# A hybrid decoder layer on eight cores: projections moved ahead of the bias rows, and the first two slabs interleaved

## The chip, the cores and the metric

One Trainium2 chip runs one program on its 8 cores, each with its own share of the tokens and no exchange between them. The metric is the device time of one execution, taken on the slowest of the 8 cores, in microseconds (us). An execution is a little longer than its span, which runs from the first to the last instruction.

## The reference

One inference step of one layer. `h = x @ w_in` (1024 input columns, 4096 output columns) is split eight ways into `qa, ka, va, ga, qb, fb, ib, gb`, 512 columns each. Two token mixers read them:

- attention with 8 heads of 64, over keys at distances 0, d, 2d, ... for three pairs (window, dilation): (128, 1), (512, 4), (2048, 16), merged by their softmax denominators. Each score gets a relative-position bias: a table of 32 buckets by 8 heads (`rel_bias`), looked up by the logarithmic bucket of the distance;
- a gated linear recurrence with 4 heads and a state of 128 x 128: `f = lb + (1 - lb) * sigmoid(fb)`, `S = diag(f) S + (1 - f) i^T`, `o = S^T q`, where `i` is `ib` and `q` is `silu(qb) / sqrt(128)`.

Both are gated by `silu` of `ga` and `gb`, concatenated, projected by `w_out`, added to the residual and layer-normalised. 2048 prompt tokens and 8 samples of 8 new tokens (with caches of 2048 keys) go through it. Everything is float32, and `lb` is a running sum of a softmax over `lb_param`.

## The kernel before, in words

A core owns 256 prompt tokens and one sample, but runs the recurrence over its whole past, a window of 2048 tokens in eight slabs of 256. For a slab `s`, TensorE makes four kinds of products, called groups and listed in order by `plan()` (L177):

- F(s, 0) and F(s, 1): the forget gates `fb` of the slab, two heads each: 48 products of 128x128 weights by 256 tokens (`columns`, L441);
- I(s, 0) and I(s, 1): the values `ib` of the slab, 24 products each of 128 tokens by 512 columns (`rows`, L453);
- two groups O(2s), O(2s + 1): one 128-column tile each of `qb, qa, ga, gb` for the core's own 264 tokens, 24 products each of width 264 (L476).

Every float32 operand is split in two fp32r parts, a rounded one and the rest, and three products are made of the parts. A piece (a quarter of a slab's tokens, a quarter of a weight) is loaded to a staging buffer by a transfer on SyncE's queue (SP, L1607), rounded by ScalarE (`round_piece`, L840), and its rest is formed by VectorE (`rest_of_piece`, L1068: staged minus rounded, two inputs in SBUF). Pieces go in one fixed order through all three engines; a piece's transfer is issued once the piece that last held its buffer is split (`staged`, L365: five buffers in turn for the first 15 pieces, then three). Before slab 0 come the `first` pieces: the slab's four token pieces `xw`, four weights `f`, the own tokens `xo`, the first own weight `o`, four weights `i`. Behind each group, ScalarE first evacuates it from PSUM (`evacuate`, L853; three banks in turn, so that group n + 3 waits for the evacuation of group n) and then rounds the pieces that `after` lists for it; VectorE forms their rests and then does the group's own work. For an F group of the past that is `decay` (L1096): gates, a scan along the tokens, a copy, the decayed keys. `turn_keys` (L495) transposes those keys on TensorE behind F(s + 1, 0), `keep_turned` (L918) evacuates them, and `add_state` (L504) multiplies them with the values behind O(2s + 2).

The bias comes first of all. A one-hot matrix `expand` (33 rows by 3526 columns, the last row for masks and `log n`) is loaded by ScalarE's queue, and `bias_rows` (L486) multiplies it with the table in seven float32 products of up to 512 columns, in two PSUM banks in turn; `keep_bias_rows` (L1088) copies each to `vec_sb` between two rests of pieces. GpSimd (POOL) then stores `vec_sb` to HBM (L1477), and ScalarE's first evacuation waits for this (L863), since `vec_sb` lies over the buffer `fb`. Later two transfers repeat the rows in HBM (L1482), and attention loads them far behind. GpSimd also multiplies each own tile by its sigmoid (`gate_own`, L1419), and before the second one ScalarE waits for the first (L876).

Before TensorE's loop over the groups stand these two lines, and before ScalarE's loop its rounding of all first pieces and an Exp for `lb` (`bounds`, L849, with VectorE's part at L1073):

```python
                bias_rows()
                pe.wait_ge(const, 16 * 5)
```

Behind the slabs come the keys and values, the owned part of the recurrence, attention, the cache of the sample and the output projection.

Of the kernel before, what the change touches and what calls it, by code (L numbers as in the profile page):

```python
# [16 lines left out]
F32 = mybir.dt.float32  # L17
F32R = mybir.dt.float32r
# [6 lines left out]
P = 128  # L25
# [55 lines left out]
BURST = RAW * (RAW + MORE)  # L81
# [9 lines left out]
def shape_constants():  # L91

    expand = np.zeros((BUCKETS + 1, NV), np.float32)
# [14 lines left out]
    for x in range(LD):  # L108
# [3 lines left out]
        if n:  # L112
            expand[buckets(np.array([dist]))[0], LT + x] = 1 / SCALE
            expand[BUCKETS, LT + x] = np.log(n) / SCALE
        else:
            expand[BUCKETS, LT + x] = NEG
# [60 lines left out]
def plan():  # L177
# [8 lines left out]
    first += [("xo", 0, p) for p in range(4)] + [("o", 0)] + [("i", k) for k in range(4)]  # L186
    for s in range(NSA):
# [29 lines left out]
def build(nc, a, o):  # L217
# [17 lines left out]
    with ExitStack() as whole:  # L235
# [9 lines left out]
        def overlay(side, *sets):  # L245

            made, room = [], 0
            for buffers in sets:
# [8 lines left out]
        lbp, lbs, ng_col, table = sb("lbp", [P, 2, HB]), sb("lbs", [P, 4, HB]), sb("ng_col", [P, 1]), sb("table", [BUCKETS + 1, HA])  # L257
# [16 lines left out]
        (vec_sb,), (fb, E, kd, khn, more), (kodd, kden) = overlay(  # L274
            "left",
            [("vec_sb", [HA, NV], F32)],
# [10 lines left out]
            qperm, kmask, stage, prob, probT, _, vd, v4, v16, bias, S0, khnS), (_, pt, mix, z, xt, lgb, lbb, wd, wexp, mn, dsum, st, mv, rstd) = overlay(  # L287
# [14 lines left out]
             ("dsum", [P, NBLK, HA], F32), ("st", [ROWS, 2, 6], F32), ("mv", [ROWS, 2], F32), ("rstd", [ROWS, 2], F32)])  # L302
# [13 lines left out]
        expand_sb = fdv[0:BUCKETS + 1, 0:NV]  # L316
# [4 lines left out]
        one_set, exp_landed, vec_product, vec_copied, vec_kept, repeated, e_set = sems(  # L321
            "b", "one_set", "exp_landed", "product", "copied", "kept", "repeated", "e_set")
# [86 lines left out]
        vec_parts = [(x, min(512, NV - x)) for x in range(0, NV, 512)]  # L409
        units = [(2 * g + x, c, b) for g in range(NG) for c, b in ((0, 0), (0, 1), (1, 0), (1, 1), (2, None)) for x in range(2)]  # L410
# [19 lines left out]
        with nc.Block() as block:  # L430
            @block.tensor
            def _(pe):
# [1279 lines left out]
```

## Time and profile before

| | |
|---|---|
| median of 3 runs | 563.39 us (563.07 to 566.47) |
| the profiled execution | 564.2 us |
| its span, slowest core (core 1) | 562.4 us |
| spans of the 8 cores | 549.5 to 562.4 us |
| TensorE busy, core 1 | 525.1 us, 93% of the span |
| VectorE, ScalarE, GpSimd busy | 232.7, 172.9, 94.2 us |
| loaded from and stored to HBM | 64.81 and 17.05 MB |

All times of a row count from the start of the core's span. In a timeline a row is a run of equal instructions: start, length, engine, line, and in brackets the idle time just before and what ended it. A product's length holds its pipelined part; the pace of a run is its length over its count. The granted clock is a share of 2.4 GHz: 1.00 is that, 0.50 is 1.2 GHz.

### The profile page before, as it was taken

What the parts mean: (1) busy time and instruction counts of PE and PEld (TensorE: products, weight loads), DVE (VectorE), ACT (ScalarE), POOL (GpSimd) and SP (SyncE); (2) the same over time, 40 slices, a digit from 0 to 9 for tenths busy, and PEclk for the clock granted to TensorE, in tenths of its full rate; (3) what the DMA queues carried; (4) which work ended last, traced back from release to release, by engine and by line L of the source; (5) the groups of instructions that cost most, each with busy time, mean ns of one, the idle gap of its engine ahead of it and who ended that gap; (6) DMA issues with size and microseconds to landing.
All of it is one profiled execution on the core that took longest, in us unless ns stands there. A gap on an engine that the chain in (4) does not pass through costs nothing.

```text
span 562.4 us, 9245 instructions; the slowest of 8 cores (549.5 to 562.4 us)
## 1 busy us (share of the span) xinstructions
PE 525.1 (93%) x3773; PEld 442.7 (79%) x3773; DVE 232.7 (41%) x519; ACT 172.9 (31%) x378; POOL 94.2 (17%) x118
## 2 busy tenths in 40 slices
PE   4979999999999999999999999998989999799792
PEld 0668989899999989898887789986869567587461
DVE  3755434424262522225485522202000565742756
ACT  3462222323232312235520223013212655553100
POOL 1000111000011101110010000002024922655012
PEclk9999999999999999999999999999998999958987
DMA  8853785212124554666521203007498683953701
GB/s 225 218 178 105 119 215 168 86 58 82 57 47 143 148 151 133 180 139 209 186 60 39 86 14 101 1 22 170 106 312 177 139 188 53 239 170 99 188 19 59
DMA packets 40834, 71.54 MB, mean 127 GB/s; under 512 B 9367, under 2 KB 24487, under 8 KB 40367
## 3 DMA queue, kind: packets, MB, share of 16 engines
q1 hardware_dynamic: 36412, 55.06, 35.1%
q0 software_dynamic: 3696, 15.29, 11.5%
q10 hardware_dynamic: 684, 0.60, 0.5%
q8 instruction: 30, 0.49, 0.4%
q14 instruction: 12, 0.10, 0.1%
HBM read 64.81 MB, written 17.05 MB: 146 GB/s over the span
## 4 chain that ended last, share of the span: by engine, by line
PE 77%; DMA 8%; DVE 7%; ACT 3%; issue 3%; SPq 1%; POOL 1%; DVEq 0%; ACTq 0%; POOLq 0%
PE banks L449 30%; PE banks L460 27%; DMA raw<-in_w_f 2%; PE banks L651 2%; PE banks L512 2%; PE banks L669 2%; DMA raw<-in_w_i 2%; PE banks L765 1%; PE banks L533 1%; DMA pt<-partials 1%; PE banks L632 1%; PE banks L672 1%; DMA raw<-in_x_kv 1%; PE banks L501 1%; DMA raw<-in_w_v 1%
## 5 line engine op out<-in xcount | busy, mean ns | idle before, releaser
L460 PE MATMUL banks<-W,X 128*128 128x512 f32 (+1 forms) x648 | 156.3, 399 | 3.5 <-ACT fb L869 3.5
L449 PE MATMUL banks<-X,W 128*128 128x256 f32 (+2 forms) x1248 | 158.8, 288 | 0.0
L449 PEld LDWEIGHTS banks<-X,W 128*128 128x128 f32 x1248 | 155.3, 192 | 2.2 <-issue 1.9
L460 PEld LDWEIGHTS banks<-W,X 128*128 128x128 f32 (+1 forms) x648 | 120.3, 188 | 32.9 <-ACT fb L869 3.7
L1071 DVE TENSOR_TENSOR X<-raw,X 128x512 fp32r<-128x512 f32 (+2 forms) x50 | 34.3, 702 | 130.6 <-ACT X L847 130.6
L449 PE MATMUL banks<-Xo,Wo 128*128 128x264 f32 x384 | 49.0, 283 | 0.0
L449 PEld LDWEIGHTS banks<-Xo,Wo 128*128 128x128 f32 x384 | 48.0, 188 | 0.7
L1071 DVE TENSOR_TENSOR Wo<-raw,Wo 128x1024 fp32r<-128x1024 f32 x16 | 19.6, 1222 | 51.3 <-ACT Wo L847 51.3
L847 ACT ACTIVATE X<-raw 128x512 fp32r<-128x512 f32 (+2 forms) x50 | 30.9, 636 | 23.4 <-DMA raw<-in_x_kv 14.0
L1228 DVE CUSTOM_DVE_ANT_0 prob<-banks,bias 128x384 f32<-128x384 f32 (+2 forms) x48 | 19.4, 419 | 39.1 <-PE banks L627 16.6
L964 ACT ACTIVATE prob<-prob,stage 128x384 f32<-128x384 f32 (+2 forms) x48 | 24.1, 501 | 29.9 <-DVE stage L1228 29.7
L882 ACT ACTIVATE fdv<-banks 128x512 f32<-128x512 f32 x16 | 9.6, 597 | 59.2 <-PE banks L460 59.2
L651 PE MATMUL banks<-ident,prob 128*128 128x128 f32 x96 | 21.1, 321 | 4.1 <-DVE probT L1237 3.8
L916 ACT ACTIVATE vst<-banks 128x512 f32<-128x512 f32 (+1 forms) x11 | 6.6, 597 | 58.8 <-PE banks L460 58.8
L651 PEld LDWEIGHTS banks<-ident,prob 128*128 128x128 f32 x96 | 11.7, 162 | 14.6 <-issue 9.7
L1071 DVE TENSOR_TENSOR W<-raw,W 128x1024 fp32r<-128x1024 f32 x14 | 17.0, 1221 | 14.4 <-ACT W L847 14.3
L1425 POOL TENSOR_TENSOR own_ga<-own_ga,sgm 128x264 f32<-128x264 f32 x4 | 3.0, 750 | 114.8 <-ACT own_ga L878 114.8
L869 ACT ACTIVATE fb<-banks 128x512 f32<-128x512 f32 x12 | 7.2, 597 | 48.1 <-PE banks L449 48.1
L1446 POOL DMA_DIRECT2D vrow<-vst x11 | 6.1, 557 | 92.1 <-ACT vst L916 92.1
L1461 POOL TENSOR_TENSOR wout<-raw,wout 128x1024 fp32r<-128x1024 f32 x8 | 19.2, 2418 | 10.6 <-ACT wout L976 10.6
L491 PE MATMUL banks<-fdv,table 33*8 33x512 f32 (+1 forms) x14 | 12.1, 1038 | 8.1 <-DMA table<-in_rel_bias 7.1
L1237 DVE COPY probT<-banks 128x256 f32<-128x256 f32 (+1 forms) x40 | 18.9, 473 | 1.7 <-PE banks L651 1.7
(218 smaller groups left out, 612.8 us busy)
## 6 DMA issues: line engine op xcount, KB each, us to landing
raw<-in_w_o SPq DMA_DIRECT2D x16, 512.0 KB, 5.6
raw<-in_x_win SPq DMA_DIRECT2D x26, 256.0 KB, 3.7
raw<-in_x_kv SPq DMA_DIRECT2D x16, 256.0 KB, 2.8
raw<-in_w_out SPq DMA_DIRECT2D x8, 512.0 KB, 4.5
out_vwin_s<-in_cache_v POOLq DMA_DIRECT2D x8, 510.0 KB, 7.0
vrow<-vst POOLq DMA_DIRECT2D x10, 256.0 KB, 2.4
raw<-in_w_f SPq DMA_DIRECT2D x4, 512.0 KB, 6.1
out_kwin_s<-in_cache_kT POOLq DMA_DIRECT2D x8, 256.0 KB, 5.4
```

Source lines behind the costliest of these rows:

```text
L449: mm = pe.matmul(out, w[wp][:, k], X[:, xp, k, c0:c0 + n], start=(k == 0 and m == 0), stop=(k == KD - 1 and m == 2))
L460: mm = pe.matmul(out, X[:, xp, k, c0:c0 + m], rows_of(wp, k), start=(k == 0 and n == 0), stop=(k == KD - 1 and n == 2))
L491: pe.matmul(banks[0:HA, 6 + n % 2, 0:w], table[:], expand_sb[:, x:x + w], start=True, stop=True).then_inc(vec_product, 1)
L512: mm = pe.matmul(banks[:, 5, c], khn[:, t, c], v[:, 2 * (s % 2) + t, c], start=(t == 0), stop=(t == 1))
L651: mm = pe.transpose(banks[:, 4 + n % 2, i * P:(i + 1) * P], prob[:, n % 4, i * P:(i + 1) * P], ident[:])
L669: mm = pe.matmul(o_ps[:, b], pT[:, i * P:(i + 1) * P], vd[:, g % 2, 2 * b + i, w], start=(i == 0), stop=(i == 2))
L847: nc.scalar.activation(hi, r, ACT.Copy).then_inc(hi_done, 1)
L964: ins = nc.scalar.activation(pr, pr, ACT.Exp, bias=to[:, DA + 1:DA + 2], scale=-1.0, accum_out=to[:, DA:DA + 1])
L1071: tt(lo, r, hi.bitcast(F32), ALU.subtract).then_inc(split_done, 1)
L1228: ins = nc.vector.tensor_tensor_reduce(prob[:, n % 4, cols], banks[:, 2 + n % 2, cols], bias[:, g % 2, x, c0:c0 + w], -SCALE, 3e38, ALU.ad ...
L1237: nc.vector.tensor_copy(probT[:, n % 4, 0:w], banks[:, 4 + n % 2, 0:w]).then_inc(pt_done, 1)
L1461: ptt(wout[:, k, 1], raw[:, n % RAW], wout[:, k, 0].bitcast(F32), ALU.subtract).then_inc(wo_lo, 1)
```

## The change

The order of the first groups is written out by hand: F, F, O, F, F, O, I, I, O, I, I, O for slabs 0 and 1, so that both use a weight when it is there; from slab 2 on nothing is different. The weights `i` leave the `first` pieces, which are now 13, and the five staging buffers serve the first 30 pieces. `expand` has two more rows: `log n` is written as three parts that fp32r holds. It is loaded by SP's queue behind the piece ("o", 0), to partitions 64 and up of `fdv`; GpSimd copies it in two parts (1536 and 1990 columns) to an fp32r buffer, and the table is split in two fp32r parts. The bias rows become fp32r products, two for each stretch of columns: three stretches behind O(0), four behind F(1, 1), in three banks in turn. `vec_sb` now lies in `fdv`, so that the first F group waits for nothing and I(0, 0) waits for the store.

```diff
-BURST = RAW * (RAW + MORE)
+BURST = 2 * RAW * (RAW + MORE)
+ONES = 3
...
-    first += [("xo", 0, p) for p in range(4)] + [("o", 0)] + [("i", k) for k in range(4)]
-    for s in range(NSA):
+    first += [("xo", 0, p) for p in range(4)] + [("o", 0)]
+    names += [("F", 0, 0), ("F", 0, 1), ("O", 0), ("F", 1, 0), ("F", 1, 1), ("O", 1),
+              ("I", 0, 0), ("I", 0, 1), ("O", 2), ("I", 1, 0), ("I", 1, 1), ("O", 3)]
+    after[("F", 0, 0)] = [("xw", 1, 0), ("xw", 1, 1)]
+    after[("F", 0, 1)] = [("xw", 1, 2), ("xw", 1, 3)]
+    after[("O", 0)] = [("o", 1), ("i", 0)]
+    after[("F", 1, 0)] = [("i", 1), ("i", 2)]
+    after[("F", 1, 1)] = [("i", 3)]
+    after[("O", 1)] = [("o", 2)]
+    after[("I", 0, 1)] = [("xw", 2, 0)]
+    after[("O", 2)] = [("o", 3), ("xw", 2, 1)]
+    after[("I", 1, 0)] = [("xw", 2, 2)]
+    after[("I", 1, 1)] = [("xw", 2, 3)]
+    after[("O", 3)] = [("o", 4)]
+    for s in range(2, NSA):
...
+        VEC_PARTS = (range(3), range(3, len(vec_parts)))
...
-                def bias_rows():
-                    pe.wait_ge(exp_landed, 32)
-                    for n, (x, w) in enumerate(vec_parts):
-                        if n >= 2:
-                            pe.wait_ge(vec_copied, n - 1)
-                        pe.matmul(banks[0:HA, 6 + n % 2, 0:w], table[:], expand_sb[:, x:x + w], start=True, stop=True
-                                  ).then_inc(vec_product, 1)
+                def bias_rows(part):
+                    pe.wait_ge(exp_rounded, part + 1)
+                    pe.wait_ge(table_lo, 1)
+                    for n in VEC_PARTS[part]:
+                        x, w = vec_parts[n]
+                        if n >= 3:
+                            pe.wait_ge(vec_copied, n - 2)
+                        for m, t in enumerate(table_parts):
+                            mm = pe.matmul(banks[0:HA, 5 + n % 3, 0:w], t[:], expand_r[:, x:x + w], start=(m == 0), stop=(m == 1))
+                        mm.then_inc(vec_product, 1)
...
-                bias_rows()
-                pe.wait_ge(const, 16 * 5)
                 for n in range(NGR):
                     group(n)
                     g = names[n]
+                    if g == ("O", 0):
+                        bias_rows(0)
+                        pe.wait_ge(const, 16 * 5)
+                    if g == ("F", 1, 1):
+                        bias_rows(1)
...
-                            if s == 0:
-                                act.wait_ge(vec_kept, 16)
-                            else:
+                            if s:
                                 act.wait_ge(kd_done, 2 * (s - 1) + g[2] + 1)
...
+                        elif g == ("I", 0, 0):
+                            act.wait_ge(vec_kept, 16)
...
-                act.dma_start(expand_sb, a["expand"]).then_inc(exp_landed, 16)
                 act.wait_ge(one_set, 1)
-                act.dma_start(table[0:BUCKETS, :], a["rel_bias"]).then_inc(exp_landed, 16)
+                act.dma_start(table[0:BUCKETS, :], a["rel_bias"]).then_inc(table_landed, 16)
...
                 for x in first_pieces:
                     round_piece(x)
+                act.wait_ge(table_landed, 16)
+                nc.scalar.activation(table_parts[0][:], table[:], ACT.Copy).then_inc(table_hi, 1)
                 bounds()
...
-                for n, x in enumerate(first_pieces):
+                for x in first_pieces:
                     rest_of_piece(x)
-                    if 0 <= n - 1 < len(vec_parts):
-                        keep_bias_rows(n - 1)
+                dve.wait_ge(table_hi, 1)
+                tt(table_parts[1][:], table[:], table_parts[0][:].bitcast(F32), ALU.subtract).then_inc(table_lo, 1)
                 bounds()
                 for n in range(NGR):
                     g = names[n]
                     for x in after.get(g, ()):
                         rest_of_piece(x)
+                    if g in (("O", 0), ("F", 1, 1)):
+                        for i in VEC_PARTS[g[1]]:
+                            keep_bias_rows(i)
...
+                nc.gpsimd.memset(E[:, :, 0:1], 1.0).then_inc(e_set, 1)
+                pool.wait_ge(exp_landed, 16)
+                for cols in (slice(0, 3 * 512), slice(3 * 512, NV)):
+                    nc.gpsimd.tensor_copy(expand_r[:, cols], expand_sb[:, cols]).then_inc(exp_rounded, 1)
+                pool.wait_ge(exp_rounded, 2)
+                gate_own(0)
                 pool.wait_ge(vec_copied, len(vec_parts))
-                pool.dma_start(vec, vec_sb[:]).then_inc(vec_kept, 16)
+                pool.dma_start(vec, vec_sb).then_inc(vec_kept, 16)
                 pool.wait_ge(vec_kept, 16)
-                nc.gpsimd.memset(E[:, :, 0:1], 1.0).then_inc(e_set, 1)
-                gate_own(0)
                 gate_own(1)
...
                     sp.dma_start(r, source_of(x)).then_inc(raw_landed[buffer], 16)
+                    if x == ("o", 0):
+                        sp.dma_start(expand_sb, a["expand"]).then_inc(exp_landed, 16)
```

## Rows read from the trace of the kernel before

**Rows 1.** The profile's page, head: the span and the cores.

```profile
span 562.4 us, 9245 instructions; the slowest of 8 cores (549.5 to 562.4 us)
```

**Rows 2.** Spans by core: span, mean granted clock of TensorE.

```profile
core 5: 561.6 us, clock 0.969
```

**Rows 3.** Chain of waits, core 1, 0 to 100 us: start, length, what.

```profile
39.45 12.94 PE banks L460 x48
52.39 8.59 PE banks L449 x72
60.98 0.87 PE banks L501 x8
...
70.41 1.78 PE banks L512 x16
72.20 11.12 PE banks L460 x48
83.32 8.59 PE banks L449 x72
```

**Rows 4.** Timeline of TensorE, core 1: start, length, line, operation, count, idle before.

```profile
11.72 8.51 PE L491 MATMUL banks<-fdv,table 33*8 33x512 f32 x10 [1.00 <-DVE vec_sb L1091]
20.15 12.94 PE L449 MATMUL banks<-X,W 128*128 128x256 f32 x96
...
39.45 12.94 PE L460 MATMUL banks<-W,X 128*128 128x512 f32 x48 [3.46 <-ACT fb L869]
```

**Rows 5.** Stretches, core 1: busy time and count by engine, clock, DMA share, GB/s.

```profile
2.50:22.50 20.00, 14.36 (x25) 3.68 (x26) 12.48 (x17) 10.20 (x13) 0.69 (x1) 1.00 0.86 236
...
24.10:32.90 8.80, 8.80 (x77) 8.80 (x76) 3.42 (x3) 4.01 (x4) 0.10 (x1) 1.00 0.94 265
39.45:43.10 3.65, 3.65 (x10) 2.90 (x11) 3.12 (x5) 2.98 (x6) 0.92 (x1) 0.60 0.26 94
```

**Rows 6.** Transfers of the first 60 us: queue, count, size each, us to landing.

```profile
fdv<-in_expand ACTq DMA_DIRECT2D x1, 454.5 KB
bias_vec<-vec_sb POOLq DMA_DIRECT2D x1, 110.2 KB, 5.5
```

**Rows 7.** Timeline of ScalarE, core 1: columns as in rows 4.

```profile
24.55 1.06 ACT L847 ACTIVATE Wo<-raw 128x1024 fp32r<-128x1024 f32 x1 [1.95 <-DMA raw<-in_w_o]
...
38.80 0.60 ACT L869 ACTIVATE fb<-banks 128x512 f32<-128x512 f32 x1
```

**Rows 8.** Timeline of VectorE, core 1: columns as in rows 4.

```profile
25.64 1.22 DVE L1071 TENSOR_TENSOR Wo<-raw,Wo 128x1024 fp32r<-128x1024 f32 x1 [1.66 <-ACT Wo L847]
...
35.75 1.23 DVE L1071 TENSOR_TENSOR W<-raw,W 128x1024 fp32r<-128x1024 f32 x1 [1.35 <-ACT W L847]
...
39.95 0.69 DVE L1071 TENSOR_TENSOR X<-raw,X 128x512 fp32r<-128x512 f32 x1 [1.65 <-ACT X L847]
...
41.32 1.79 DVE L1111 TENSOR_TENSOR_SCAN E<-fb 128x256 f32<-128x256 f32 x2
...
43.89 0.68 DVE L1071 TENSOR_TENSOR X<-raw,X 128x512 fp32r<-128x512 f32 x1
...
45.26 1.27 DVE L1111 TENSOR_TENSOR_SCAN E<-fb 128x256 f32<-128x256 f32 x2
```

**Rows 9.** Timeline of GpSimd, core 1: columns as in rows 4.

```profile
41.64 0.92 POOL L1425 TENSOR_TENSOR own_qb<-own_qb,sgm 128x264 f32<-128x264 f32 x1 [14.15 <-ACT own_qb L878]
```

**Rows 10.** Groups of instructions by form: count, busy us, mean ns of one, idle before.

```profile
L1091 DVE COPY vec_sb<-banks 8x512 f32<-8x512 f32 (+1 forms) x7 | 4.7, 665 | 0.6 <-PE banks L491 0.6
...
L1501 POOL COPY qperm<-own_q 128x256 f32<-128x256 f32 x4 | 2.4, 631 | 0.0
L1473 POOL MEMSET ost<- 128x1024 f32 x1 | 1.0, 952 | 0.0
```

**Rows 11.** Chain of waits and timeline of ScalarE, core 5: as rows 3 and 7.

```profile
81.88 8.59 PE banks L449 x72
...
25.89 1.06 ACT L847 ACTIVATE Wo<-raw 128x1024 fp32r<-128x1024 f32 x1 [2.19 <-DMA raw<-in_w_o]
```

More of the change, by code:

```diff
@@ L91, in shape_constants @@
 def shape_constants():
-    expand = np.zeros((BUCKETS + 1, NV), np.float32)
+    expand = np.zeros((BUCKETS + ONES, NV), np.float32)
     def put(col, steps, dil):
@@ L113, in shape_constants @@
             expand[buckets(np.array([dist]))[0], LT + x] = 1 / SCALE
-            expand[BUCKETS, LT + x] = np.log(n) / SCALE
+            rest = np.float32(np.log(n) / SCALE)
+            for row in range(BUCKETS, BUCKETS + ONES):
+                short = (np.array(rest).view(np.uint32) & np.uint32(0xFFFF0000)).view(np.float32)
+                expand[row, LT + x], rest = short, rest - short
         else:
@@ L256, in build @@
         ident, masks, smask = sb("ident", [P, P]), sb("masks", [P, 1 + len(LEVELS), CQ], U8), sb("smask", [NT, 4, NT], U8)
-        lbp, lbs, ng_col, table = sb("lbp", [P, 2, HB]), sb("lbs", [P, 4, HB]), sb("ng_col", [P, 1]), sb("table", [BUCKETS + 1, HA])
+        lbp, lbs, ng_col, table = sb("lbp", [P, 2, HB]), sb("lbs", [P, 4, HB]), sb("ng_col", [P, 1]), sb("table", [BUCKETS + ONES, HA])
+        table_parts = [sb(f"table_{n}", [BUCKETS + ONES, HA], F32R) for n in ("hi", "lo")]
         OWN_KIND = ("qb", "q", "ga", "gb")
@@ L271, in build @@
         A = ost[:].rearrange("p b (a s) -> p (b a) s", s=CH)
-        (vec_sb,), (fb, E, kd, khn, more), (kodd, kden) = overlay(
+        (fb, E, kd, khn, more), (kodd, kden) = overlay(
             "left",
-            [("vec_sb", [HA, NV], F32)],
             [("fb", [P, HB, SLAB], F32), ("E", [P, HB, SLAB + 1], F32), ("kd", [P, HB, SLAB], F32), ("khn", [P, 2, WB], F32),
@@ L286, in build @@
         (X0, X1, Xo, Wo, fdv), (_, vst, kd3, qd, at, khn3), (
-            qperm, kmask, stage, prob, probT, _, vd, v4, v16, bias, S0, khnS), (_, pt, mix, z, xt, lgb, lbb, wd, wexp, mn, dsum, st, mv, rstd) = overlay(
+            qperm, kmask, stage, prob, probT, _, vd, v4, v16, bias, S0, khnS), (_, pt, mix, z, xt, lgb, lbb, wd, wexp, mn, dsum, st, mv, rstd), (_, expand_r) = overlay(
             "left",
@@ L315, in build @@
         v = v.rearrange("p (n w) -> p n w", n=4)
-        expand_sb = fdv[0:BUCKETS + 1, 0:NV]
+        expand_sb, vec_sb = fdv[64:64 + BUCKETS + ONES, 0:NV], fdv[64:64 + HA, 0:NV]
         banks = whole.enter_context(nc.psum_tensor("banks", [P, 8, 512], F32))
@@ L320, in build @@
         const, sig_done, gated = sems("g", "const", "sig_done", "gated")
-        one_set, exp_landed, vec_product, vec_copied, vec_kept, repeated, e_set = sems(
-            "b", "one_set", "exp_landed", "product", "copied", "kept", "repeated", "e_set")
+        one_set, table_landed, table_hi, table_lo, exp_landed, exp_rounded, vec_product, vec_copied, vec_kept, repeated, e_set = sems(
+            "b", "one_set", "table_landed", "table_hi", "table_lo", "exp_landed", "exp_rounded", "product", "copied", "kept", "repeated", "e_set")
         chain, exped, bounded = sems("l", "chain", "exped", "bounded")
@@ L506, in add_state @@
                     pe.wait_ge(evacuated, group_of[("I", s, 1)] + 1)
[L507 to L508 removed]
+                    pe.wait_ge(upd_done, s) if s else pe.wait_ge(vec_copied, len(vec_parts))
                     for h in range(HB):
@@ L1090, in keep_bias_rows @@
                     dve.wait_ge(vec_product, n + 1)
-                    nc.vector.tensor_copy(vec_sb[:, x:x + w], banks[0:HA, 6 + n % 2, 0:w]).then_inc(vec_copied, 1)
+                    nc.vector.tensor_copy(vec_sb[:, x:x + w], banks[0:HA, 5 + n % 3, 0:w]).then_inc(vec_copied, 1)
                 def gates(buf, h):
```

5 lines of the change are left out of this document (2 added, 3 removed).

## The prediction

> **What bounds the kernel now.** I read the page's head first, then the spans by core, the chain of waits over the start, and the engines' timelines there. The span is 562.4 us on the slowest core [rows 1]; the execution lasted 564.2 us, 0.8 above the median of 563.39, so a span stands for a median 1.0 us longer. From 39.45 us on the chain is TensorE's own work with no gap: I(0), O1 with F(1, 0), turned keys, state, I(1), then O3 with the next F [rows 3]. Whatever the start gives or takes is carried by that chain to the end. Before it lie three things [rows 4]: bias products until 20.2 us, F(0) and O(0) until 36, and 3.46 us idle until ScalarE has evacuated F(0, 0). In the chain O3 ends at 83.32 + 24/72 x 8.59 = 86.2 us. I compare this end, since both orders have then done slabs 0 and 1.
>
> Other cores differ. Core 5, with a span of 561.6 [rows 2], ends O3 at 84.7 by the same sum [rows 11]. The slowest core sets the time, so both count.
>
> **The change, part by part.**
>
> *The bias products leave the front.* Seven float32 products (14 instructions) held TensorE until 20.2 us. As 14 fp32r products at the pace of the 512-column ones, 11.12 / 48 = 0.23 us each [rows 3], they take 3.2 us, 1.4 behind O(0) and 1.8 behind F(1, 1). Removing them does not give 13 us, because TensorE then runs into the transfers and the two other engines.
>
> *`expand` leaves the first transfers.* 454.5 KB [rows 6] at 236 GB/s, the rate of the first 20 us [rows 5], are 2.0 us. The 13 first pieces still hold 4.9 MB, so the last of them, ("o", 0), lands 2.0 us earlier: ScalarE rounds it at 24.55 - 2.0 = 22.55 [rows 7]. TensorE can start at some 9 us and work through F(0) in the order in which the weights arrive, but O(0) waits for this piece. Whether it does F(0) at the lower clock is covered by that wait.
>
> *What then paces the start is the round trip through ScalarE and VectorE*, which the hand-written order moves to this place. On core 1, each step by a row:
>
> - The rest of ("o", 0) is formed 2.31 us after its rounding begins (24.55 to 26.86) [rows 7, 8]: 24.85.
> - ScalarE evacuates F(0, 0) only behind all first pieces and the `lb` chain. From the end of the last piece's rest (36.98) to the end of the evacuation (39.40) went 2.42 us [rows 7, 8], and the new split of the small table adds perhaps 0.15: 27.4.
> - It then rounds xw(1, 0) and xw(1, 1). The first rest ended 1.24 us after the evacuation (40.64) [rows 7, 8], the second takes 0.6 more: 29.25.
> - VectorE does `decay(0, 0)` before the rests of xw(1, 2) and xw(1, 3). From the one rest to the next went 3.3 us (40.64 to 43.89) [rows 8], and the rest takes 0.6: 33.1.
> - F(1, 0) can use only the first two of its four token pieces before that. TensorE (O(0) until 27.7, the bias products until 29.1) does 12 products and waits. Behind the wait: 36 products of 0.119 us, 4.3; turned keys 0.87; F(1, 1) 5.7 [rows 3]: 44.1.
> - The seventh bias stretch needs the bank of the fourth, whose copy stands on VectorE behind the rest of i3, and i3 is rounded behind the evacuation of F(1, 1): 0.6 + 1.06 + 1.23 + 0.67 = 3.6 us [rows 7, 8, 10], and 0.4 for the last products: 48.1. TensorE loses 2.3 us here; O(1) is queued behind.
> - O1 2.9, I(0) 11.1, O2 and state 4.6, I(1) 11.1, O3 2.9 [rows 3]: 80.7.
>
> *GpSimd's copies of `expand`.* This is the cost that the diff does not show. While GpSimd's product of an own tile ran (41.64 to 42.56) [rows 9], the two scans beside it took 1.79 us, against 1.27 for the next two [rows 8]: an operation of VectorE with two inputs in SBUF waited for it. The rests of pieces, the scans and the `lb` chain are such operations. `expand`, now 482 KB, lands about 2.1 us behind ("o", 0), at 24.7, just where the `lb` chain and the first rests stand. A copy of this shape is not in the trace. The nearest rows are a strided GpSimd copy, 631 ns for 256 columns or 2.46 ns each, and a fill of 1024 columns in 952 ns, 0.93 each [rows 10]; the first is the same operation, the second the same plain, long access. I take 1.0 ns, near the fill: 1.5 and 2.0 us, running from 24.7 to 28.4 with a short VectorE step between them. They either delay the `lb` chain by up to 1.6 us or the rest of xw(1, 0) by some 0.5 to 1; I take 1.3. Below, it can cost nothing (0); at 2.46 ns the copies last until 33.5, and the rest of xw(1, 0) ends at 34.1, not 28.65: 5.4 us. With 1.3, O3 ends at 82.0, 59.5 us after the rounding of ("o", 0) begins.
>
> The Trainium skill's page "GPSIMD Engine Reference", section "Elementwise — side-by-side cycle accounting", puts a loop of at most two operations at 1.03 cycles an element, bound by its ports. At 1.2 GHz that would be an estimated 3.0 us for both copies, and the sum would come out some 0.5 us lower.
>
> *What is hidden.* The store of `vec_sb` takes 5.5 us [rows 6] from the last copy, and I(0, 0)'s evacuation, which now waits for it, is due only 14 us behind it, before I(1, 0) reuses the bank. `gate_own(0)` stands behind the copies, but ScalarE needs it first for O(1), 20 us later. SP's added transfer stands ahead of the xw(1) pieces, 2.1 us that fall under the `lb` chain. Rings of five buffers only bring later pieces earlier. If O(1) came 15 us sooner, these covers would be gone.
>
> **Sum.** Core 1: 82.0 against 86.2, -4.2, so 558.2. Core 5 rounded ("o", 0) at 25.89 [rows 11]; 23.89 + 59.5 = 83.4 against 84.7, -1.3, so 560.3. Core 1 had lost more than core 5 by its idle time and the lower clock behind it [rows 4, 5]. The slowest span becomes about 560.3, and the median 561.3: -2.1 us, 0.4%. One per cent is 5.6 us, about what a measurement of this kernel tells from no change.
>
> **Rivals.**
>
> *Faster: transfers pace the start, and the copies get in nobody's way.* VectorE was busy 12.5 of the 20 us in which the first pieces were split [rows 5], seven bias copies of 0.67 among it [rows 10]. Without these the buffers turn faster, and at the 265 GB/s of 24 to 33 us [rows 5] the 4.9 MB would take 2.2 us less. With that and the 1.3 us of the copies back, the slowest span falls by 3.5 more, to 556.8; the median is 557.8. Against it: the transfer engines were already 86% busy.
>
> *Slower: GpSimd's copies hold VectorE off.* The place is the rest of xw(1, 0), first in VectorE's order behind the `lb` chain, with everything of slab 1 queued behind it. At 2.46 ns a column core 5 loses 4.1 more: +2.8, a span of 564.4. TensorE then idles some 4 us ahead of F(1, 0), which is more than the 3.46 after which its granted clock was 0.60, half speed, for most of 3.65 us; those 48 products took 12.94 instead of 11.12 [rows 3, 4, 5], so another 1.8: 566.2, a median of 567.2. It decides above about 1.75 ns a column, where core 5 has lost 2.1 us and the slowest span is 562.4 again. The Trainium skill's page "SBUF — State Buffer", section "Who interferes with whom", states that a VectorE instruction with two SBUF inputs and a GpSimd one that reads SBUF exclude each other for the whole instruction. By that rule this rival's mechanism holds and only its length is open; the trace agrees, with 1.79 us against 1.27.
>
> *Nothing moves.* The projections begin earlier, but ("o", 0) lands when it did, since all eight cores load at once. Then core 5 ends 2.0 - 1.3 = 0.7 later than before, at 562.3, core 1 still earlier, and the median is 563.3.
>
> **How the numbers follow.** Forecast 0.50, faster 0.20, slower 0.22, nothing moves 0.08. The faster case lies at the edge of 1%, but with the low clock of the tail falling otherwise on the slowest core some of it and a little of the forecast lie beyond: 0.19 in all. Of the slower case, only what exceeds its price passes 569: 0.12. Within 1%: 0.69. The range goes from 556, somewhat below the faster case, to 567.5, the end of the slower one.
>
> **What the changed profile would show.** The first projections before 10 us. ("o", 0) rounded near 22.5 on core 1. GpSimd's two copies near 25 us with their lengths, and beside them a rest of token pieces longer than 0.69 us or a late `lb` chain. TensorE idle in F(1, 0), released by VectorE, and again some 2 us in the bias products behind F(1, 1). O3 at about 82 us. The prediction is wrong if F(1) runs without those waits (O3 near 77, and a median of 557 or less), or if the copies last beyond 31 us.

## The result and the profile after

The changed kernel took 571.12 us (median of four runs, 570.26 to 571.79), the kernel before 564.08 on the same chip: ratio 1.0118, 95% interval [1.0081, 1.0155]. It is slower by 1.2%, where 561.3 us had been forecast and the range ended at 567.5. The profiled execution lasted 570.8 us. Here and below a ratio goes before a quotient of medians, since it compares undisturbed executions on one chip.

The head of the changed kernel's page, against [rows 1]:

```profile
span 569.0 us, 9250 instructions; the slowest of 8 cores (555.7 to 569.0 us)
```

Its spans by core, with the mean granted clock of TensorE; core 5 answers to [rows 2]:

```profile
core 3: 569.0 us, clock 0.954
...
core 5: 566.6 us, clock 0.954
```

Core 3 is now the slowest. Its TensorE over the start, and into O(3) (timeline: start, length, line, operation, count, and in brackets the idle time before and who ended it), answers to [rows 4]:

```profile
9.64 14.28 PE L468 MATMUL banks<-X,W 128*128 128x256 f32 x96 [9.64 <-DVE W L1096]
27.45 4.70 PE L468 MATMUL banks<-Xo,Wo 128*128 128x264 f32 x24 [3.53 <-DVE Wo L1096]
32.08 0.40 PE L513 MATMUL banks<-expand_r,table_hi 35*8 35x512 f32 x1
...
38.56 6.06 PE L468 MATMUL banks<-X,W 128*128 128x256 f32 x36 [2.88 <-DVE X L1096]
44.46 1.04 PE L523 MATMUL banks<-ident,kd 128*128 128x128 f32 x8
45.25 5.92 PE L468 MATMUL banks<-X,W 128*128 128x256 f32 x48
...
54.78 0.37 PE L513 MATMUL banks<-expand_r,table_hi 35*8 35x454 f32 x1 [2.12 <-DVE fdv L1116]
...
55.28 4.72 PE L468 MATMUL banks<-Xo,Wo 128*128 128x264 f32 x24
59.84 11.27 PE L479 MATMUL banks<-W,X 128*128 128x512 f32 x48
70.95 3.06 PE L468 MATMUL banks<-Xo,Wo 128*128 128x264 f32 x24
...
86.76 3.06 PE L468 MATMUL banks<-Xo,Wo 128*128 128x264 f32 x24
```

Read it from the top. The projections begin before 10 us, as the change says. Then TensorE has three long waits, each for VectorE: 3.53 us for ("o", 0), 2.88 in the middle of F(1, 0) for a rest of token pieces, 2.12 for the copy that frees a bank for the seventh bias stretch. (On cores 0, 1, 2 and 7 it also waits 0.84 to 1.39 us for GpSimd's first copy, ahead of the bias products behind O(0).) And groups of the same shape differ in length: O(0) and O(1) take 4.70 and 4.72 us, O(2) and O(3) 3.06; the 36 products in F(1, 0) take 6.06, or 0.168 each, where F(1, 1) has 0.123 each. From I(0) on there is no wait left.

The stretches of core 3 give the granted clock (next to last columns: clock, DMA share, GB/s); 0.5 would be the lower level, 1.2 GHz, throughout, 1.00 the upper, 2.4 GHz:

```profile
28.00:32.00 4.00, 4.00 (x22) 3.94 (x20) 1.24 (x5) 3.06 (x5) 1.62 (x2) 0.57 0.57 204
...
38.60:44.40 5.80, 5.80 (x36) 5.80 (x37) 5.70 (x11) 0.00 (x0) 0.00 (x0) 0.71 0.59 192
45.30:51.00 5.70, 5.70 (x50) 5.67 (x48) 5.50 (x10) 1.85 (x2) 0.00 (x0) 1.00 0.59 184
...
56.00:60.00 4.00, 4.00 (x22) 4.00 (x22) 3.30 (x8) 0.00 (x0) 0.74 (x1) 0.61 0.30 50
```

So the clock fell behind each of the three waits. The other engines of core 3 around the first two of them (timeline, ScalarE, GpSimd and VectorE in order of time) answer to [rows 7, 8]:

```profile
25.08 1.06 ACT L871 ACTIVATE Wo<-raw 128x1024 fp32r<-128x1024 f32 x1 [3.53 <-DMA raw<-in_w_o]
...
29.29 0.60 ACT L891 ACTIVATE fb<-banks 128x512 f32<-128x512 f32 x1
30.38 3.73 POOL L1507 CAST expand_r<-fdv 35x1536 fp32r<-35x1536 f32 x2 [28.09 <-DMA fdv<-in_expand]
30.77 1.31 ACT L871 ACTIVATE X<-more 128x512 fp32r<-128x512 f32 x2 [0.89 <-DMA more<-in_x_win]
31.43 3.22 DVE L1096 TENSOR_TENSOR X<-more,X 128x512 fp32r<-128x512 f32 x2 [2.65 <-ACT X L871]
...
37.82 1.28 DVE L1096 TENSOR_TENSOR X<-raw,X 128x512 fp32r<-128x512 f32 x2
```

The one-hot matrix landed at 30.38, 5.3 us behind the rounding of ("o", 0), and ScalarE then waited 0.89 us for the first piece of xw(1), which stands behind the matrix in SP's queue. GpSimd's two copies took 3.73 us together, and the two rests of VectorE beside them 3.22; the next two, with GpSimd silent, 1.28.

**One measure for all kernels.** The rounding of ("o", 0) begins at a time that differs by 0.9 us between kernels whose work up to there is the same (23.8 to 24.7). So I compare O(3)'s start with it: before, ("o", 0) 25.37 and O(3) 80.67, 55.3 apart; after, 24.70 and 86.13, 61.4 apart (means over the eight cores of the profiled execution). The loss of 5.46 us at O(3) carries most of the 7.0 us of time. What comes behind O(3) differs by core, between -4.4 and +6.8 us, and by +0.5 in the mean; I don't explain it.

### The profile page after: what moved, and what is told of

Its sections match the earlier page's. It is cut to its first block, busy times and chain, and to the rows that moved or that the text cites. A ratio compares the mean times of both kernels' runs of the same rounds, so it can differ in the third digit from the quotient of the medians.

```text
span 569.0 us, 9250 instructions; the slowest of 8 cores (555.7 to 569.0 us)
## 1 busy us (share of the span) xinstructions
PE 522.2 (92%) x3773; PEld 447.7 (79%) x3773; DVE 234.7 (41%) x520; ACT 172.7 (30%) x379; POOL 97.9 (17%) x120
## 4 chain that ended last, share of the span: by engine, by line
PE 75%; DVE 7%; DMA 4%; issue 3%; ACT 3%; POOL 1%; DVEq 0%; ACTq 0%; POOLq 0%
PE banks L468 28%; PE banks L479 27%; DMA raw<-in_x_kv 3%; PE banks L786 2%; PE banks L672 2%; PE banks L533 2%; PE banks L690 2%; PE banks L554 1%; DMA raw<-in_w_v 1%; PE banks L653 1%; PE banks L693 1%; PE banks L523 1%; POOL rstd L1571 1%; PE banks L648 1%; DVE X L1096 1%
## 5 line engine op out<-in xcount | busy, mean ns | idle before, releaser
L468 PE MATMUL banks<-X,W 128*128 128x256 f32 (+2 forms) x1248 | 162.2, 291 | 12.8 <-DVE W L1096 9.6
L468 PEld LDWEIGHTS banks<-X,W 128*128 128x128 f32 x1248 | 158.0, 195 | 14.6 <-DVE W L1096 9.9
L1096 DVE TENSOR_TENSOR X<-raw,X 128x512 fp32r<-128x512 f32 (+2 forms) x46 | 31.5, 704 | 121.4 <-ACT X L871 121.3
L468 PE MATMUL banks<-Xo,Wo 128*128 128x264 f32 x384 | 52.3, 295 | 3.5 <-DVE Wo L1096 3.5
L468 PEld LDWEIGHTS banks<-Xo,Wo 128*128 128x128 f32 x384 | 51.0, 200 | 4.9 <-DVE Wo L1096 3.7
L1096 DVE TENSOR_TENSOR Wo<-raw,Wo 128x1024 fp32r<-128x1024 f32 x14 | 17.1, 1221 | 44.6 <-ACT Wo L871 44.6
L871 ACT ACTIVATE X<-raw 128x512 fp32r<-128x512 f32 (+2 forms) x46 | 28.3, 636 | 17.4 <-DMA raw<-in_x_kv 16.7
L871 ACT ACTIVATE W<-raw 128x1024 fp32r<-128x1024 f32 x14 | 14.8, 1059 | 10.0 <-DMA raw<-in_w_v 5.3
```

The source lines that it names most:

```text
L468: mm = pe.matmul(out, w[wp][:, k], X[:, xp, k, c0:c0 + n], start=(k == 0 and m == 0), stop=(k == KD - 1 and m == 2))
L871: nc.scalar.activation(hi, r, ACT.Copy).then_inc(hi_done, 1)
L1096: tt(lo, r, hi.bitcast(F32), ALU.subtract).then_inc(split_done, 1)
```

## The experiments

Theory A: the loss lies in where the bias work was put (the matrix ahead of xw(1) in SP's queue, GpSimd's copies beside VectorE's rests, the bank that the seventh stretch waits for, and the lower clock behind such waits). Theory B: the interleaved order itself loses. Edits are to the changed kernel unless said otherwise. All results together, in us; means over eight cores, from the rounding of ("o", 0), but for the first two columns, and for the second O(1), which is the length of that group:

```
kernel          ("o",0)  1st proj.  xw(1) rounded  F(1,1) end  O(1) start  O(1)  O(3)   ratio to before
before          25.4     20.3                                        -     3.06  55.3   1
after           24.7      9.8       5.9            26.0        30.2        4.52  61.4   1.0118 [1.0081, 1.0155]
order_only      25.3     20.3       4.7            23.7        23.6        3.06  53.4   0.9949 [0.9920, 0.9978]
order_again     25.5     20.3       4.6            23.5        23.3        3.06  53.1   0.9972 [0.9941, 1.0002]
copy_late       23.8      9.4       6.2            24.2        29.4        5.22  61.4   1.0073 [1.0042, 1.0105]
four_pieces     24.3      9.7       5.9            24.4        29.4        4.76  60.9   1.0071 [1.0045, 1.0097]
split_331       23.9      9.2       5.7            26.1        27.6        3.19  58.2   1.0033 [1.0010, 1.0057]
pool_load       24.5      9.6       4.7            22.4        26.7        4.89  58.4   1.0039 [1.0011, 1.0067]
transfer_kept   24.9      9.7       7.1            25.4        29.6        4.98  61.4   1.0071 [1.0047, 1.0096]
expand_early    27.1     13.7       4.7            22.0        26.1        4.78  57.7   1.0074 [1.0046, 1.0102]
filled          23.9      9.4       6.0            26.0        30.1        3.16  60.0   1.0090 [1.0061, 1.0120]
mended          24.5      9.7       4.7            21.2        22.6        3.19  53.3   0.9949 [0.9920, 0.9978]
bias_in_idle    24.9      9.5       3.6            28.1        28.5        3.17  58.4   1.0031 [1.0008, 1.0055]
idle_early      26.5      9.3       2.9            23.1        23.5        3.17  53.4   0.9986 [0.9956, 1.0016]
```

### order_only: the order without the bias work

The kernel before with the new plan of groups and pieces and the doubled BURST; the float32 bias products stay in front, with everything that belongs to them.

```diff
-    first += [("xo", 0, p) for p in range(4)] + [("o", 0)] + [("i", k) for k in range(4)]
-    for s in range(NSA):
+    first += [("xo", 0, p) for p in range(4)] + [("o", 0)]
+    names += [("F", 0, 0), ("F", 0, 1), ("O", 0), ("F", 1, 0), ("F", 1, 1), ("O", 1),
...
```

> The kernel before with the new order of the first groups, pieces and staging buffers alone; the bias rows stay float32 products ahead of everything, with their one-hot matrix loaded first by ScalarE's queue. Measure: start of the fourth own tile O3, mean of the 8 cores: 80.7 us before, 86.1 us after the change. Theory A (what the change lost, it lost by where the bias work was put: the transfer of the one-hot matrix ahead of the second slab's pieces, GpSimd's copies beside VectorE, the wait for a bank behind F(1, 1), and the lower clock behind these): with the projections from 20 us, F(0) and O(0) end at 36, by then the second slab's pieces are split, and TensorE runs on without a wait: O3 starts near 78.5, 2 us earlier than before, median about 562. Theory B (the interleaved order itself is what costs, because it asks for the second slab's pieces and decays earlier than the engines can give them): O3 at 83 or later, median 566 or more.

561.26 us, ratio 0.9949 [0.9920, 0.9978]: faster than the kernel before, and O(3) at 78.7. The timeline of its TensorE, core 3:

```profile
19.60 13.46 PE L462 MATMUL banks<-X,W 128*128 128x256 f32 x96
32.89 3.06 PE L462 MATMUL banks<-Xo,Wo 128*128 128x264 f32 x24
35.79 5.85 PE L462 MATMUL banks<-X,W 128*128 128x256 f32 x48
...
48.01 3.06 PE L462 MATMUL banks<-Xo,Wo 128*128 128x264 f32 x24
50.91 11.29 PE L473 MATMUL banks<-W,X 128*128 128x512 f32 x48
```

From F(0) on no bracket of idle time stands on any row, and every O group takes 3.06 us. The first projection begins at 19.60, ten microseconds later than in the changed kernel, and I(0) nine earlier. Theory B falls: the order gains 2.0 us at O(3), as it fills the wait of TensorE ahead of I(0), which was 3.46 us on core 1 [rows 4] and 1.65 in the mean over the cores. The whole loss, 61.4 - 53.4 = 8.0 us, belongs to the rest of the change.

### split_331 and filled: the seventh stretch

split_331 moves the seventh stretch's product behind O(1); it leaves everything else.

```diff
-        VEC_PARTS = (range(3), range(3, len(vec_parts)))
+        VEC_PARTS = (range(3), range(3, 6), range(6, 7))
...
+                    if g == ("O", 1):
+                        bias_rows(2)
```

> The changed kernel with the seventh bias stretch moved from behind F(1, 1) to behind O1, so that no product there waits for a bank whose copy stands behind the rest of i3. Theory A: the idle of 2.1 us goes, and with it the lower clock of O1 (4.7 us where the same 24 products take 3.06): O3 starts 3 to 4 us earlier than in the changed kernel, mean near 82.5; median 567 to 568. Theory B: O1 then waits for something else and O3 stays within 1 us of 86.1.

565.72 us, O(3) 3.2 us nearer. More than the 2.12 us of the wait itself came back, and O(1) is at 3.19 on all eight cores instead of 4.52 in the mean. `filled` asks whether that second part is the wait's doing. It keeps the wait and has TensorE compute through it:

```diff
+                        if n == 6:
+                            o1 = group_of[("O", 1)]
+                            pe.wait_ge(evacuated, o1 - 2)
+                            for _ in range(16):
+                                pe.matmul(banks[:, o1 % 3, 0:SLAB], tiles_of(0)[0][:, 0], x_slab("xw", 1)[:, 0, 0, 0:SLAB], start=True, stop=True)
```

> The changed kernel with 16 added products of 256 columns, whose sums are overwritten, on TensorE ahead of the product of the seventh stretch, so that its 2.1 us wait there is filled (some 2.0 us of work at the full clock). Nothing else is changed. If the lower clock of O(1) (4.5 us instead of 3.06, mean over the cores) comes from this idle stretch: O(1) 3.06 to 3.3 us, O(3) starts at 84.4 to 85.2 instead of 86.1, the time is 569.5 to 570.5 us. If the clock is low there for another reason (it stays at the level at which the bias products ran): the added products run at some 0.21 us each, 3.4 us, and O(1) stays at 4.5: O(3) at 86.8 to 87.5, 571.5 to 573.

Core 3's TensorE, timeline:

```profile
49.83 2.14 PE L514 MATMUL banks<-X,W 128*128 128x256 f32 x16
52.02 0.37 PE L518 MATMUL banks<-expand_r,table_hi 35*8 35x454 f32 x1
...
52.52 3.17 PE L468 MATMUL banks<-Xo,Wo 128*128 128x264 f32 x24
```

The added products ran at 0.13 us each, so at the upper level, and O(1) took 3.16 or 3.17 on all eight cores. It started as late as before (30.1 against 30.2), and O(3) came 1.4 us nearer, although 2 us of useless work had been added. (The times don't tell the two kernels apart: 569.7 us, and the intervals of the two ratios overlap.) So the lower clock of O(1) comes with the idle stretch, not with the bias products ahead of it, and its price is 1.4 us on top of the 2.12. For the wait in F(1, 0) no such run was made.

### pool_load, transfer_kept and expand_early: the matrix

pool_load has GpSimd's queue load the matrix straight into the fp32r tile when f's last piece is split: nothing in SP's queue, no copies.

```diff
-                pool.wait_ge(exp_landed, 16)
-                for cols in (slice(0, 3 * 512), slice(3 * 512, NV)):
-                    nc.gpsimd.tensor_copy(expand_r[:, cols], expand_sb[:, cols]).then_inc(exp_rounded, 1)
-                pool.wait_ge(exp_rounded, 2)
+                pool.wait_ge(split_done, piece_of[("f", 3)] + 1)
+                pool.dma_start(expand_r[:], a["expand"]).then_inc(exp_landed, 16)
...
-                        sp.dma_start(expand_sb, a["expand"]).then_inc(exp_landed, 16)
```

> The changed kernel with the one-hot matrix loaded by GpSimd's queue straight into the fp32r tile: it is no longer in SP's queue ahead of the pieces of xw(1,*), and the two GpSimd copies are gone. Changed kernel: the rounding of (o,0) starts at 24.7 us, the last own-tile group O(3) at 86.1 us (means over the cores), 571.1 us. Theory A (the bias work's place costs: the transfer in SP's queue, the copies beside VectorE's rests, the waits of TensorE behind them and the lower clock after those): the first two rests of xw(1,*) are back at 1.3 us instead of 3.2, the pieces land 1 to 2 us earlier, O(3) starts at 82.5 to 84, the time is 567.5 to 569. Theory B (the interleaved order of projections and own-tile groups itself costs): O(3) stays at 86, 570.5 to 571.5. Theory C (only VectorE's serial chain behind the seventh stretch counts, which then waits longer, as with the late copy): O(3) at 85.2, 568.5 to 570.5.

566.26 us, O(3) 3.0 us nearer. Transfer and copies left together, so transfer_kept, an edit of pool_load, puts the transfer back into SP's queue, and nothing reads what it brings:

```diff
+                        sp.dma_start(expand_sb, a["expand"]).then_inc(exp_rounded, 16)
...
+                sp.wait_ge(exp_rounded, 16)
```

> pool_load with one addition: SP's queue also carries the 482 KB of the one-hot matrix behind (o,0), as in the changed kernel, into its old buffer, where nothing reads it. The products read the copy that GpSimd's queue loads earlier, and there are no GpSimd copies beside VectorE's rests. It tells the place in SP's queue from the copies. O(3) minus the rounding of (o,0) was 61.4 us in the changed kernel and 58.4 in pool_load (means over the cores). If the transfer ahead of xw(1,*) is what pool_load gained: 60.5 to 61.5, time 569 to 571 us. If it is the copies: 58 to 59, 566 to 567.5 us. Both by halves: 59.5 to 60.2.

568.73 us, and the 3.0 us are back (61.4). Core 3 rounded ("o", 0) at 23.23 in the one and at 23.25 in the other, so that their rows can be laid side by side (timeline, ScalarE then TensorE). pool_load:

```profile
27.43 0.60 ACT L891 ACTIVATE fb<-banks 128x512 f32<-128x512 f32 x1
27.93 1.14 ACT L871 ACTIVATE X<-more 128x512 fp32r<-128x512 f32 x2
...
25.59 3.16 PE L468 MATMUL banks<-Xo,Wo 128*128 128x264 f32 x24 [2.31 <-DVE Wo L1096]
...
33.71 6.04 PE L468 MATMUL banks<-X,W 128*128 128x256 f32 x36 [1.86 <-DVE X L1096]
```

transfer_kept:

```profile
27.46 0.60 ACT L891 ACTIVATE fb<-banks 128x512 f32<-128x512 f32 x1
30.48 1.30 ACT L871 ACTIVATE X<-more 128x512 fp32r<-128x512 f32 x2 [2.43 <-DMA more<-in_x_win]
...
25.61 4.72 PE L468 MATMUL banks<-Xo,Wo 128*128 128x264 f32 x24 [2.10 <-DVE Wo L1096]
...
36.34 5.91 PE L468 MATMUL banks<-X,W 128*128 128x256 f32 x36 [2.70 <-DVE X L1096]
```

With the matrix ahead of it, xw(1) lands 2.4 us behind the evacuation that was to hide it; without, it is there already. So a place in SP's queue costs what it delays, down to O(3). But the run doesn't show that the copies are free: the matrix travels twice in it, and xw(1) is rounded 7.1 us after ("o", 0), where the changed kernel has 5.9. The changed kernel's own rows divide its 3 us better. Against pool_load, xw(1) is rounded 5.9 - 4.7 = 1.2 us later, and the first two rests take 3.22 - 1.29 = 1.9 us longer beside the copies: 3.1 together, by the trace. Of the copies, copy_late below tests the second one alone.

expand_early gives the matrix back its place ahead of all pieces and keeps the copies:

```diff
+                act.dma_start(expand_sb, a["expand"]).then_inc(exp_landed, 16)
...
-                    if x == ("o", 0):
-                        sp.dma_start(expand_sb, a["expand"]).then_inc(exp_landed, 16)
```

> The changed kernel with the one-hot matrix loaded first on ScalarE's queue, as the kernel before has it, and not between (o,0) and xw(1,0) on SP's queue; the GpSimd copies stay, and then run as soon as it has landed. Theory A: the first projection starts about 2 us later than 9.8 us (its pieces share the transfer engines with the matrix), (o,0) is rounded at 24.7 to 25.4, the pieces of xw(1,*) land 2 to 4 us earlier behind (o,0), the rests of xw(1,*) are free of the copies, and O(3) starts at 82.5 to 84.5: 567.5 to 569.5 us. Theory B: O(3) at 86 to 87, 571 to 572. If pool_load gains and this does not, it is the copies and not the place of the transfer.

567.95 us. The distance to O(3) falls by 3.7, but ("o", 0) is rounded 2.4 us later, and the first projection begins 3.9 later: most of the price was moved, and 1.3 us were saved. O(3) at 84.8 missed theory A's 82.5 to 84.5 by a little.

### copy_late and four_pieces: VectorE's order

copy_late lets the second copy wait for the rest of xw(1, 3); four_pieces rounds and splits all of xw(1) behind F(0, 0).

```diff
+                    if cols.start:
+                        pool.wait_ge(split_done, piece_of[("xw", 1, 3)] + 1)
...
+    after[("F", 0, 0)] = [("xw", 1, p) for p in range(4)]
```

(The first two lines are copy_late's, the last one four_pieces'.)

> The changed kernel with GpSimd's second copy (1990 columns, needed only by the products behind F(1, 1)) held back until the last piece of the second slab is split. Theory A (the copies hold VectorE off): the two rests of xw(1, 0) and xw(1, 1), 3.22 us in the changed kernel on the slowest core, take about 1.3 to 1.9; everything up to F(1, 0) comes 1.3 to 2 us earlier, the second copy now falls on the decay of the second half, which is not on the path; O3 mean 84.1 to 84.8, median about 569.5. Theory B (the pieces' own landing decides, the copies only fill a wait): O3 within 0.5 us of 86.1, median 571.

> The changed kernel with all four token pieces of slab 1 rounded and split behind F(0, 0), ahead of the first decay, instead of two and two. Theory A (F(1, 0) waits for VectorE's order, not for transfers): the wait of 2.9 us inside F(1, 0) goes to below 1 us, the turned keys then wait for the decays instead, some 1 to 2 us; O3 mean 83.5 to 85, median 569 to 570. Theory B: the later two pieces have not landed by then, F(0, 0)'s decay is only delayed and O3 stays at 86 or goes to 87.

copy_late gained 1.8 us up to the end of F(1, 1) (24.2 for 26.0), which is the price of the second copy there, but nothing up to O(3) (61.4 again), a miss. Core 3, timeline of VectorE, GpSimd and TensorE:

```profile
32.37 1.56 DVE L1096 TENSOR_TENSOR X<-more,X 128x512 fp32r<-128x512 f32 x2 [3.05 <-ACT X L871]
...
37.88 2.26 DVE L1119 TENSOR_SCALAR fb<-fb,lbs 128x256 f32<-128x256 f32 x2
40.17 1.79 DVE L1136 TENSOR_TENSOR_SCAN E<-fb 128x256 f32<-128x256 f32 x2
...
38.02 1.97 POOL L1509 CAST expand_r<-fdv 35x1990 fp32r<-35x1990 f32 x1 [5.24 <-DVE X L1096]
...
54.12 0.37 PE L513 MATMUL banks<-expand_r,table_hi 35*8 35x454 f32 x1 [3.00 <-DVE fdv L1116]
```

The rests took 1.56 instead of 3.22, but the copy now ran beside the decay: two gate products 2.26 instead of 0.73, and the scans behind them stand beside GpSimd's next work, 1.79 instead of 1.27. The gate products have one large input, so it is not only operations with two inputs in SBUF that a copy of GpSimd holds up. VectorE's chain is serial up to the bank of the seventh stretch, where TensorE waited 3.00 instead of 2.12; with that wait and an O(1) of 5.22 instead of 4.52 in the mean, the 1.8 us were gone. Moving a copy along a chain that is late everywhere moves its price along. four_pieces went the same way: 1.6 us gained up to the end of F(1, 1), of which 0.5 were left at O(3), less than forecast.

### mended: the three repairs together

pool_load, four_pieces and the seventh stretch behind O(1), in one kernel.

> The changed kernel with three edits together: the one-hot matrix loaded by GpSimd's queue straight into the fp32r tile (no copies), all four pieces of xw(1,*) rounded and split behind F(0,0), and the seventh bias stretch's product behind O(1). Theory A: the losses of the front are apart from each other and add up: TensorE does not wait at the seventh stretch, the groups run at the full clock (O(1) 3.06 to 3.3 us), O(3) starts at 76.5 to 79 us, which is before the 80.7 of the kernel before and about the 78.7 of order_only; the time is 558.5 to 562 us, ratio 0.990 to 0.996 to the kernel before. Theory B: the bias products between the projections cost by themselves (low clock, bank waits), O(3) at 80 to 82, 563 to 565 us.

561.0 us, ratio 0.9949 [0.9920, 0.9978]; O(3) at 77.8. F(1, 0) runs through without a wait on all eight cores, and O(1) takes 3.19 on all; on cores 2 to 5 the turned keys then wait 1.15 to 1.88 us for VectorE's decayed keys. Core 1's TensorE, timeline:

```profile
28.71 4.68 PE L467 MATMUL banks<-Xo,Wo 128*128 128x264 f32 x24 [3.60 <-DVE Wo L1097]
34.80 5.93 PE L467 MATMUL banks<-X,W 128*128 128x256 f32 x48
40.57 1.03 PE L522 MATMUL banks<-ident,kd 128*128 128x128 f32 x8
41.36 5.90 PE L467 MATMUL banks<-X,W 128*128 128x256 f32 x48
48.68 3.19 PE L467 MATMUL banks<-Xo,Wo 128*128 128x264 f32 x24
```

8.1 us came back, more than 3.0, 3.2 and 0.5 apart (6.7). The surplus lies behind F(1, 1): up to its end pool_load and four_pieces had gained 3.6 and 1.6 us apart, and mended 4.8, no more than the two; but from there to O(3) they lost 0.6 and 1.1 again, at the seventh stretch and in O(1), and mended did not. Yet this is just where order_only stands (53.4), whose projections begin ten microseconds later. The early projections do bring O(0) forward, to 2.4 us behind the rounding of ("o", 0), for which it waits, instead of 8.4 in order_only, where it waits for nothing. But this lead of 6.1 us is spent by O(3): fourteen bias products, which were hidden in front, stand on the path (3.2 us), O(0) runs 1.0 us longer at the lower clock (4.04 against 3.06 in the mean), F(1, 0) and the wait for the decayed keys take 0.9 more, and smaller differences make the rest.

### bias_in_idle, idle_early, order_again: a better front?

bias_in_idle, an edit of mended, puts the first three stretches into the wait for ("o", 0), and the `lb` chain and their copies ahead of its rest; the next three go behind O(0), the seventh behind F(1, 1).

```diff
+                    if g == ("F", 0, 1):
+                        bias_rows(0)
                     if g == ("O", 0):
-                        bias_rows(0)
+                        bias_rows(1)
```

> mended with the products of stretches 0 to 2 in TensorE's wait for (o,0) (behind F(0,1) instead of behind O(0)), 3 to 5 behind O(0), the seventh behind F(1,1), and with VectorE's copies of 0 to 2 and the lb chain ahead of the rounding and rest of (o,0). mended has O(3) at 77.8 us (mean over the cores), with the first projection at 9.65 and (o,0) at 24.5. If what mended still lost is the products on the path behind O(0) and the lower clock of O(0) (mean 4.04 us instead of 3.16) and of what follows: F(1,0) starts 1.5 to 2 us earlier, O(3) at 75 to 76.5, time 558 to 560 us, ratio 0.990 to 0.993. If the landing of xw(1,*) or VectorE's decay takes the gain back: O(3) at 77 to 78, 560.5 to 561.5.

> order_only once more, on the same chip as bias_in_idle: bias rows of the kernel before at the front, new order of groups and pieces alone. It was 561.3 us, ratio 0.9949 [0.9920, 0.9978]. If the new order alone is the gain and the bias work in the front adds nothing: the same ratio again, 0.993 to 0.997, and bias_in_idle beats it only by what its O(3) is ahead (78.7 minus that one's, 2 to 3.5 us, at most 0.6%).

A miss: 565.91 us, O(3) at 83.3. Core 1, timeline of TensorE and VectorE:

```profile
27.70 0.59 PE L512 MATMUL banks<-expand_r,table_hi 35*8 35x512 f32 x1 [3.99 <-DMA expand_r<-in_expand]
...
28.75 0.68 DVE L1118 COPY fdv<-banks 8x512 f32<-8x512 f32 x1 [6.20 <-PE banks L512]
...
31.17 1.22 DVE L1098 TENSOR_TENSOR Wo<-raw,Wo 128x1024 fp32r<-128x1024 f32 x1
```

The matrix, issued at 18.6 us, lands at 27.7, and ("o", 0), rounded at 23.23, gets its rest at 31.17, behind three copies that wait for it. order_again repeated order_only's 53 us and gave 0.9972 [0.9941, 1.0002]. idle_early is bias_in_idle with the load issued some nine microseconds earlier:

```diff
-                pool.wait_ge(split_done, piece_of[("f", 3)] + 1)
+                pool.wait_ge(split_done, piece_of[("f", 0)] + 1)
```

> bias_in_idle with one edit: GpSimd's queue issues the load of the one-hot matrix behind the split of f's first piece (about 9.5 us) instead of its last (about 19 us). In bias_in_idle the first bias products wait 4 to 6 us for it behind F(0,1), and (o,0)'s rest queues behind VectorE's copies of them: O(0) starts at 33.9 us instead of mended's 26.9, O(3) at 83.3 instead of 77.8. If that landing is all that went wrong there: the matrix lands by 21, the products run at 25 to 27, (o,0) is rounded at 25 to 26 (up to 1 us later by the shared engines), O(0) starts at 28, O(3) at 75.5 to 77.5, time 558.5 to 561 us, ratio 0.989 to 0.995. If moving the bias products ahead of O(0) costs by itself (copies ahead of the rest, lower clock of O(0)): O(3) at 78 to 80, 561.5 to 563.5.

Again a miss, 564.19 us. Four cores had O(3) at 76.9 to 77.5, as forecast, the other four at 81.5 to 84.1. TensorE of one of each, core 1 and then core 4 (timelines):

```profile
23.00 8.31 PE L467 MATMUL banks<-X,W 128*128 128x256 f32 x48 [4.67 <-DVE W L1098]
```

```profile
21.08 3.11 PE L467 MATMUL banks<-X,W 128*128 128x256 f32 x24 [0.99 <-DVE W L1098]
```

On core 1 the second half of F(0) waited 4.67 us for f's weights, and on the other three late cores a part of it waited 1.96 to 3.57; with the load issued later, in bias_in_idle, no core waited more than 1.2 us there. So the matrix held up f's own weights on these cores; why not on the other four stays open. The slowest core counts, so the four good ones were worth little. Of what was run, order_only and mended came out ahead of the kernel before, by some 0.3 to 0.5% (the interval of order_again just takes in no gain), and nothing separates the two.

## Why the prediction was wrong

By its own steps, on core 3, from the rounding of ("o", 0) (it forecast 59.5 us to the end of O(3); measured 86.76 + 2.9 - 25.08 = 64.6):

- **"`expand` leaves the first transfers", ("o", 0) 2.0 us earlier: mis-sized.** It was issued 2.0 us earlier (18.96 against 20.96, means), but from issue to rounding went 5.74 us instead of 4.40. The mean gain was 0.7 (up to 1.6 in kernels with the same front); core 1 had 23.93 for a forecast 22.55, and core 5 26.57, later than before [rows 11]. What slowed it was not isolated; those kernels gave 4.94 to 5.74.
- **The round trip through ScalarE and VectorE: right.** The evacuation of F(0, 0) ended 4.81 us after the rounding (forecast 4.85), and pool_load, without copies and transfer, ended its first two rests at 6.64 on core 3 (forecast 6.7).
- **"2.1 us that fall under the `lb` chain": wrong.** The matrix landed 5.3 us behind ("o", 0), not 2.1, and the rounding of xw(1) behind it came 1.0 us later than in pool_load on this core (1.2 in the mean); transfer_kept brought the delay back.
- **GpSimd's copies: pace right, price short.** 3.73 us for the two, forecast 3.5. The price of 1.3 us was 1.9, as both rests stood beside them (3.22 us against 1.28). These two steps, 1.0 and 0.6, make the 1.6 us by which the third rest was late. The prediction's estimate of 3.0 us for the copies, from the Trainium skill's page "GPSIMD Engine Reference", section "Elementwise — side-by-side cycle accounting", was below the 3.73 measured here. The Trainium skill's page "SBUF — State Buffer", section "Who interferes with whom", states the exclusion; the 3.22 against 1.28 agree.
- **The wait at the seventh stretch: right**, 2.12 on every core against 2.3.
- **The clock: left out of the sum, the step that failed most.** F(0) at the lower clock was called covered, and it was: TensorE still waited 3.53 us behind it. O(0) stood in the sum at the upper clock, 2.9 us, and took 4.70; here the wait in F(1, 0) covered that. But the sum had F(1, 0)'s 36 products at 4.3 us and O(1) at 2.9. They took 6.06, and 4.65 on the chain of waits: 1.7 us each. For O(1), filled shows the idle stretch as the cause; for F(1, 0) it is read from the granted clock of 0.71 alone. The prediction saw two waits there and priced only the waits; it had the lower clock in the slower rival alone, tied to an idle time above the 3.46 us of [rows 4]. Here waits of 2.9 and 2.1 us were enough.

1.6 + 1.7 + 1.7 + 0.1 make the 5.1 us on core 3. Over the cores' mean, the forecast's own sum had O(3) 0.7 us earlier (59.5 for 58.2 to its end, less the 2.0 at ("o", 0)). It came 5.5 later: 4.8 of the difference from such terms, 1.3 from ("o", 0). The slower rival named the right place and the lower clock in it, but as the price of copies at 2.46 ns a column; they took 1.0, the clock fell all the same, and the time went beyond this rival's 567.2. order_only was not among the rivals: the one part of the change that gained needed none of the bias work.

## What to carry to other kernels

Price a new wait of TensorE twice, for itself and for the groups behind it at the lower clock, and look for such a clock in the trace before calling a wait hidden. Work that lies under the first transfers can be free there, as the bias products were: before moving it off, ask what the engine would do earlier, and whether that ends anything sooner. A transfer put into a queue is paid by what stands behind it, and on the core where it lands last.

## What the runs showed of the hardware

Behind the same 2.12 us wait, O(1) took 4.69 to 4.72 us on seven cores of the changed kernel and 3.18 on the eighth; behind 2.1 to 2.3 us, O(0) took 3.16 on core 3 of pool_load and 4.72 on core 3 of transfer_kept. So the length of a wait alone does not tell whether the clock falls, and what does stays open. The 482 KB of the matrix, 35 rows, took 9.9 us from issue to landing on GpSimd's queue beside the pieces (core 1 of pool_load) and some 12 in SP's (core 3 of the changed kernel, issued at 18.4 and landed at 30.4); the piece ("o", 0) of 512 KB took 4.4 to 5.7 in the mean from issue until it was rounded.
